# Four fp32 matmuls of an output product placed in the tail of a recurrence, and the second halves of two products done tile by tile

**Profiler page.** How to read it: one execution, slowest core, us unless ns; L and a number is a source line. 1 busy time by engine, 2 the same in 40 slices (tenths; PEclk the granted TensorE clock), 3 DMA queues, 4 the chain that set the end, 5 groups by cost and what they waited for, 6 DMA issues and landing times.

```text
span 1901.8 us, 23268 instructions
## 1 busy us (share of the span) xinstructions
PE 1384.4 (73%) x8452; PEld 721.3 (38%) x8452; DVE 1228.1 (65%) x2650; ACT 580.2 (31%) x1420; POOL 830.5 (44%) x653
## 2 busy tenths in 40 slices
PE   6998869678577787786978747666666676765554
PEld 5775758577344443232543213222222122221110
DVE  2232883333788897757677665877776767777754
ACT  5335523333133333213243221223222222222212
POOL 4322422242356455344444444454445445445451
PEclk9999989889898889898999868788878878787787
DMA  5111342253999999999999999999999999999996
GB/s 213 68 67 45 111 157 79 87 194 107 381 420 420 419 418 419 392 421 421 420 421 420 422 347 416 420 404 422 419 416 418 413 418 410 417 417 412 415 417 260
DMA packets 101202, 635.34 MB, mean 334 GB/s; under 512 B 10944, under 2 KB 18880, under 8 KB 29024
## 3 DMA queue, kind: packets, MB, share of 16 engines
q0 software_dynamic: 73728, 536.90, 68.6%
q1 hardware_dynamic: 27360, 96.95, 14.0%
HBM read 619.00 MB, written 10.62 MB: 331 GB/s over the span
## 4 chain that ended last, share of the span: by engine, by line
DMA 41%; PE 17%; DVE 9%; POOL 5%; issue 4%; ACT 3%; DVEq 1%; POOLq 0%; SPq 0%; ACTq 0%
DMA arena<-experts,arena 40%; PE ps L1942 10%; DVE arena L2598 5%; POOL arena L1869 4%; ACT arena L2362 1%; PE ps L1897 1%; DVE arena L2454 1%; PE ps L379 1%; PE ps L381 1%; PE ps L380 1%; PE ps L2129 1%; DVEq L2387 1%; PE ps L1957 1%; ACT arena L2355 1%; PE ps L1238 0%
## 5 line engine op out<-in xcount | busy, mean ns | idle before, releaser
L1942 PE MATMUL ps<-arena 128*64 128x512 f32 x2048 | 637.6, 754 | 407.3 <-ACT arena L2362 364.4
L1869 POOL DMA_INDIRECT arena<-experts,arena x512 | 585.3, 1143 | 742.2 <-PE ps L1942 623.6
L2598 DVE CUSTOM_DVE_ANT_0 arena<-arena 128x1024 f32<-128x1024 f32 x512 | 652.0, 1279 | 338.4 <-DMA arena<-experts,arena 321.8
L1942 PEld LDWEIGHTS ps<-arena 128*64 128x64 f32 x2048 | 147.4, 158 | 757.0 <-ACT arena L2362 549.3
L2355 ACT ACTIVATE arena<-arena 128x2 f32<-128x2 f32 x256 | 52.1, 203 | 880.3 <-DVE arena L2598 880.2
L1897 PE MATMUL ps<-arena 128*128 128x256 f32 x480 | 156.5, 440 | 0.6 <-DMA arena<-w_pq 0.6
L2362 ACT ACTIVATE arena<-arena 128x64 f32<-128x64 f32 x512 | 150.2, 340 | 9.5 <-ACT arena L2355 0.8
L1897 PEld LDWEIGHTS ps<-arena 128*128 128x128 f32 x480 | 87.9, 208 | 102.0 <-issue 93.3
L372 POOL TENSOR_TENSOR w_lo<-slab,w_hi_mix 128x2048 fp32r<-128x2048 f32 (+1 forms) x10 | 46.5, 4645 | 91.9 <-ACT w_hi_mix L363 91.9
L372 POOL TENSOR_TENSOR w_lo<-slab,w_hi_mem 128x2048 fp32r<-128x2048 f32 x11 | 50.3, 4579 | 80.9 <-ACT w_hi_mem L363 80.9
L1881 POOL TENSOR_TENSOR arena<-arena 128x512 f32<-128x512 f32 x64 | 71.2, 1112 | 1.2
(11 more groups left out here) (369 smaller groups left out, 2038.6 us busy)
## 6 DMA issues: line engine op xcount, KB each, us to landing
arena<-w_pq SPq DMA_DIRECT2D x32, 512.0 KB, 8.1
slab<-w_in SPq DMA_DIRECT2D x9, 1024.0 KB, 4.8
arena<-experts,arena POOLq DMA_INDIRECT x512, 13.4
tile_spill<-arena SPq DMA_DIRECT2D x22, 256.0 KB, 3.9
slab<-w_mk SPq DMA_DIRECT2D x4, 1024.0 KB, 4.9
slab<-w_mv SPq DMA_DIRECT2D x4, 1024.0 KB, 4.7
slab<-w_out SPq DMA_DIRECT2D x4, 1024.0 KB, 4.8
slab<-w_mq SPq DMA_DIRECT2D x4, 1024.0 KB, 4.8
```

The source lines that it names most:

```text
L1869: pool.indirect_dma_start(m.ring[g % slots], None, dram["experts"], bass.IndirectOffsetOnAxis(ap=m.idx[n % 2][:, c:c + 1], axis=0)).then_i ...
L1942: last = pe.matmul(ps[W * j:W * (j + 1), ACC + half, :], m.spot[b % 2][:, i, :], m.ring[(TOPK * n + GATHERS * b + i) % slots][:, D + 512 * ...
L2598: last = dve.tensor_tensor_reduce(u, u, m.hrep[t][c % ROWS], 1.0, 0.0, ALU.mult, ALU.add, m.dot[n % 2][:, c:c + 1])
```

**Old kernel.**

- time, median of 3 runs: 1903.71 us (1900.93 to 1909.46)
- profiled execution, its own time: 1903.59 us
- its span in the trace: 1901.8 us
- TensorE matmul busy: 1384.4 us (73%)
- VectorE / ScalarE / GpSimd busy: 1228.1 / 580.2 / 830.5 us
- HBM traffic, mean: 331 GB/s
- gathers of experts (L1869): 512, 536.90 MB, first at 489.07 us
- `w_out` product, on the chain of waits: 357.80 to 385.2 us
- `w_mo` product, end: 462.1 us
- mean granted TensorE clock, 347 to 357 us: 0.50
- mean granted TensorE clock, 358 to 367 us, TensorE busy for all of it: 0.75
- DMA traffic from slice 17 of 40 to the last but one: 347 to 424 GB/s

**Reference program.**

```python
ya = rwkv7_group(pr, ...)                       # 512 columns
yb = swa_group(proj[..., RWKV_COLS:], sinks[l], bias)   # 512 columns
x = x + jnp.concatenate([ya, yb], axis=-1) @ w_out[l]
x = x + mem_xattn(rmsnorm(x, g_mem[l]), rmsnorm(mem, g_memkv[l]), w_mq[l], w_mkv[l], w_mo[l])
x = x + peer(rmsnorm(x, g_ffn[l]), w_pq[l], sub_keys[l], expert_u[l], expert_v[l])
return rmsnorm(x, g_final)
```

**Modification.** Three things are changed. The two slabs of the first half of `w_out` change places, so that the plain fp32 slab (18) is now the one that multiplies the attention blocks; half of its matmuls (k = 0 and 1, both tiles) are issued in the tail of the walk, after the matmuls of line 927 of the last tile and before the transpose of line 933; the others stay at the start of the product. And in both products (`w_out` and `w_mo`, which share `rows_product`) the second half of the columns is done tile by tile: tile 0 with slabs 2 and 3, then tile 1 with slabs 2 and 3; before it was slab 2 for both tiles, then slab 3 for both. The semaphore of a slab is raised when its last tile is done.

```diff
@@ -927,6 +927,15 @@
                     last.then_inc(S["out_ps"], 1)
+                    if t == HT - 1:
+                        slab_landed(pe, S, S_WO)
+                        for q in range(2):
+                            pe.wait_ge(S[f"d_out{q}"], 2 * HT)
+                        w = m.slab[S_WO % NSLAB][:, 0:2048].rearrange("p (k c) -> p k c", k=4)
+                        for k in range(2):
+                            for a in range(NA):
+                                pe.matmul(ps[:, 4 + a, :], m.yT[:, NF + k, P * a:P * (a + 1)], w[:, k, :],
+                                          start=(k == 0), stop=False)
                 else:
                     pe.wait_ge(S["ln"], t + 1)
@@ -1217,9 +1226,11 @@
-            for n in range(count):
+            for n, tiles in [(0, range(NA)), (1, range(NA))] + [(n, (t,)) for t in range(NA) for n in (2, 3)]:
                 half, ks = n // 2, n % 2
                 whole = first + n == S_WO
+                if first == S_WO and half == 0:
+                    ks = 1 - ks
                 if whole:
@@ -1227,12 +1238,14 @@
-                for t in range(NA):
+                for t in tiles:
                     for k in range(4):
                         if before is not None:
                             before(n, t, k)
                         o = ps[:, banks[half] + t, :]
-                        start, stop = ks == 0 and k == 0, ks == 1 and k == 3
+                        if whole and k < 2:
+                            continue
+                        start, stop = n % 2 == 0 and k == 0, n % 2 == 1 and k == 3
                         tok = slice(P * t, P * (t + 1))
@@ -1241,7 +1254,8 @@
                     if n == count - 1 and t < NA - 1:
                         last.then_inc(S[f"{sem}_t"], 1)
-                last.then_inc(S[sem], 1)
+                if t == NA - 1:
+                    last.then_inc(S[sem], 1)
@@ -2654,7 +2668,7 @@
         for name, count in (("w_mk", N_MK), ("w_mv", N_MV), ("w_out", N_WO), ("w_mq", N_MQ), ("w_mo", N_MO)):
-            for i in range(count):
+            for i in (1, 0, 2, 3) if name == "w_out" else range(count):
```

**Estimate beforehand.** Each product was taken to end on a chain of TensorE and the making of low weight parts. The terms 2.7 + 2.3 + 2 + 4 gave +11 us, taken as 10: 1914 us, range 1906 to 1920.

**Outcome.** Slower: a run takes 0.52% more time than it did.

The changed kernel takes 1912.52 us (median of 20 runs, 1907.81 to 1917.58), the kernel before 1902.16 us in the same comparison (20 runs): a ratio of 1.0052, 95% interval 1.0045 to 1.0060, so some 10 us slower. The profiled execution took 1913.21 us with a span of 1911.4 us.

A forecast was written before the change was run, and what follows sets the result against it.

The forecast's parts named there:

- Where the change acts: Serial stretch before the first gather: what the change adds or saves there should shift the whole gather stage.
- The moved matmuls free nothing: Start of `w_out`: the second slab waits for its low part until 366.8 us, TensorE idling some 4 us.
- The walk's tail: Before the transposes: four fp32 matmuls, about 4.7 us, just fit TensorE's idle 5.32 us; faster transposes may give 0.4 us.
- The work behind the waits: Last slab of both products: one tile's matmuls, not two, hide its low part: +2.7 us in `w_mo`, +2.3 in `w_out`.
- The clock: Three TensorE idle gaps of about 4 us should each end at the lower clock, 1 to 2 us each: +4 us.
- The store: End of `w_out`: slab 2's buffer comes free late, so two weight loads stand ahead of the store: +2 us.
- Tile 0's norm: Norm of tile 0 is spread somewhat better, so 10 us is taken of the sum of +11.

**Why the prediction was right in its time, and which of its terms were wrong.**

The main cause is the tile order. With the second half of the columns done tile by tile, TensorE has one tile's matmuls (2.7 us) instead of two tiles' (5.5 us) to cover the making of the last slab's low part, 1.9 us on ScalarE and 4.5 us on GpSimd. So its wait for that part grows from 1.30 to 3.94 us in `w_out` and from 1.27 to 3.94 us in `w_mo`, and 36 matmuls instead of 24 lie behind it. In such a wait, or just behind it, TensorE's clock falls to half (to 0.50 from 462 to 466 us in `w_mo`), which makes the matmuls behind it slower. The tile order put into the kernel before, alone, cost 8.7 us (ratio 1.0046, 1.0031 to 1.0062) of the 9.9 us that the whole change cost. A third buffer for high parts, which lets the low part be made ahead, took the changed kernel back to the time of the kernel before (ratio 0.9992, 0.9981 to 1.0003) with the tile order left in.

- Where the change acts. The forecast was that a loss before the first gather goes whole into the time. It did: the first gather came 10.9 us later counted from the start of the product, and the stage from there to the end took 1411.8 us against 1412.7.
- The moved matmuls free nothing. The forecast was that the second slab waits for its low part in any case. It did: the four fp32 matmuls left at the product ended after 5.37 instead of 9.39 us, and TensorE then idled 3.60 us. With the tile order undone and only the moved matmuls left, the kernel measured 1.5 us slower than before, with no change inside its interval (0.8 us faster to 3.6 slower).
- The walk's tail: a small miss. The moved matmuls were to fit into an idle 5.32 us, and I expected 0.4 us back from transposes at the higher clock. They did get faster (0.60 instead of 1.12 us for four), but the moved matmuls took 6.26 us instead of the 4.7 us that I had taken from half of 9.39. The granted clock was 0.50 (1.2 GHz) from 346 to 350 us and 0.57 from 350 to 352, and the 9.39 us had been measured at a mean of 0.75. From the last state matmuls to the start of the product it took 12.0 us instead of 11.8, a loss of 0.2.
- The work behind the waits: right. 2.7 us were forecast for each product, as 12 more matmuls of 0.23 us stand behind its last wait. With matmuls whose results nothing reads put into the three gaps, the clock stays up and only that work is left: `w_out` ended 2.6 us and `w_mo` a further 2.8 us later than before.
- The clock: right in kind, too small in size, and wrong in one step. I took 4 us for three gaps, each of which was to end at the lower clock. With the gaps filled in this way the end of `w_mo` came 6.2 us earlier: the second slab's 24 matmuls took 5.8 us instead of 8.4, the last 36 of `w_out` 8.5 instead of 10.1, and the last 36 of `w_mo` 8.5 instead of 10.8. The first and the third gap did end at the lower clock (0.50 from 366 to 372 us, and 0.50 from 462 to 466). The second did not: the clock was still 1.00 from 380 to 382 us, where TensorE resumed at 381.50, and fell to 0.61 and 0.54 in the next two stretches of 2 us. The Trainium skill's page TensorE: Matmul & The Clock Gate, in What's actually happening, says that the throttled clock is the default and that activity releases it. The trace agrees in that the clock was 0.50 behind the first and the third gap and 1.00 all through the two products' last slabs where the gaps were filled.
- The store: wrong. I added 2 us because two weight loads instead of one would stand close ahead of the store in its queue. The store took 7.72 us, before 7.92. The first of the two loads was indeed issued later (at 388.88 us, 3.1 us ahead of the store; before at 378.15, 7.4 us ahead), but the store took no longer for it. In either kernel 3.5 MB of loads are also issued within 3 us behind the store; which transfers gave way was not tested.
- Tile 0's norm: a small miss. I took 1 us off the sum because the norm of tile 0 would be spread better. It gained nothing. VectorE adds tile 0 of `w_out` at 386.14 us, 5.5 us ahead of tile 1, but ScalarE runs its squares only behind the high part of the next slab, at 391.05 us, and what the chain waits for next is the store, which is issued after the last matmul. Behind `w_mo` the norms take as long as before (7.75 us from VectorE's last addition to the end of the transposes in both kernels). The 0.7 us that are won between there and the first gather lie in the next matmuls, the first ones with `w_pq`: 3.67 us on the chain instead of 4.37, at a higher clock (0.90 from 481 to 483 us; in the kernel before 0.59 from 470 to 472).

So it was in part luck that the forecast time came so close: the clock's share was about 2 us too small, and the store's 2 us were not there at all, so that these two errors cancelled.

What stays open: which of the transfers around the store gave way to it; how much of the small cost of the moved matmuls comes from the exchange of the two slabs that goes with them; and whether the tile order gains anything beside a third buffer, since the kernel before was not run with one.

**What to carry to other kernels.**

Before reordering a product by output tile to finish one tile early, look at what feeds its weights: with an operand prepared on other engines into two buffers, the order that spreads each slab over all tiles is what hides the preparation, and an early tile is worth something only if the next consumer can start on it. Work moved out of a stretch gains nothing if another chain ends there at the same time (here 366.8 us against 367.2), and the hole it leaves can cost clock: behind the hole of 3.60 us the next 24 matmuls took 8.4 us instead of 5.5. Where there is room, one more buffer is the cheap cure: a third one for the high parts made the changed kernel about 11 us faster (ratio to the kernel before 0.9992 instead of 1.0052), which brought it back to the time before the change and not clearly below it.

**What the runs showed of the hardware that I had not expected.**

The clock can fall after TensorE has resumed. In the changed kernel it was 1.00 through a gap of 3.94 us and the first matmuls behind it, and 0.61 and 0.54 in the two stretches of 2 us after (382 to 386 us). With the tile order alone the same gap of 3.94 us ended at 374.61 us, and the clock was 0.74 from 374 to 376 us and 0.50 from 376 to 378. A gap whose own stretch shows the full clock can still be paid for afterwards.

VectorE waited on GpSimd. The scaling of tile 0 (a scalar-tensor-tensor of 128x1024 with two inputs in SBUF) took 3.93 us instead of 1.28 in the changed kernel, while GpSimd wrote a low part (timeline of VectorE, then of GpSimd):

```profile
392.90 3.93 DVE L1462 SCALAR_TENSOR_TENSOR arena<-arena 128x1024 f32<-128x1024 f32 x1 [0.33 <-ACT arena L1376]
...
397.42 1.28 DVE L1462 SCALAR_TENSOR_TENSOR arena<-arena 128x1024 f32<-128x1024 f32 x1 [0.33 <-ACT arena L1376]
```

```profile
391.23 4.52 POOL L372 TENSOR_TENSOR w_lo<-slab,w_hi_mem 128x2048 fp32r<-128x2048 f32 x1 [9.78 <-ACT w_hi_mem L363]
```

GpSimd's subtraction ends at 395.75 us, and VectorE is done 1.1 us later, as if it had hardly run before that. In the three kernels where the two overlap (changed, tile order alone, gaps filled) the mean of the two scalings is 2.6 us, in the others 1.28. The Trainium skill's page SBUF — State Buffer, in Who interferes with whom, says that a VectorE instruction with two SBUF inputs contends with a GpSimd instruction that reads SBUF, and that the order of issue decides which of the two is blocked; the trace agrees, with GpSimd's instruction started first (391.23 against 392.90 us) and taking its usual time (4.52 us). It cost nothing to speak of here, because the store landed only at 399.69 us.
